# Ten of a mixer's weight units get their low parts from GpSimd instead of VectorE

### What is the reference?

```python
p = h @ mix_w_in[i]
qkv, z, beta_logit, a_logit, glu_in, gates = jnp.split(p, SPLITS, axis=-1)
y_a = gated_deltanet(qkv, z, ...)      # solves (I + A) sol = rhs in chunks of 64 tokens
y_b = conformer_conv(glu_in, ...)      # has a depthwise convolution of 31 taps
g_a, g_b = jnp.split(jax.nn.sigmoid(gates), 2, axis=-1)
y = (g_a * y_a + g_b * y_b) @ mix_w_out[i]
```

### Which lines change?

In each tile of a mixer five units are left out of VectorE's list, ten in a mixer: units 6 to 10 and 14 to 18, counted from the first unit of the gates. GpSimd makes their low parts, between the tile's roots of the keys and its roots of the outputs, and who waits for a low part waits for the right engine's signal. VectorE's tables change: one unit's turn comes ahead of the first step; the first tile's units and taps move between steps; in each tile's second group two pairs of taps stand behind the first exponent's input. ScalarE's table has one side step inside the levels that stood after them before.

```diff
+def pooled_units(units):
+    first = [n for n, u in enumerate(units) if u[0] == "R" and u[1] == "mix_w_in" and u[3:5] == (0, 4112 + 2048)]
+    return [[n + 6 + 8 * t + k for t in range(NT) for k in range(NS_IN)] for n in first]
...
-ACT_STEPS_AT = (later_first(SIDE_AT[:-8] + [1, 0, 1, 1, 0, 1, 1, 0], FIRST_ACT) * (NT - 1)
-                + later_first(SIDE_AT_END[:-8] + [1, 0, 1, 1, 0, 0, 0, 0], FIRST_ACT))
-DVE_UNITS_AT = ([0, 1, 0, 0, 0, 1, 1, 2, 0, 1, 0, 1] + [0] * _LEVELS + [1, 0, 1, 0, 0, 0, 0, 0]
+_ONE = [0, 0, 0, 0, 0, 0, 1, 0] + [0] * (_LEVELS - 8)
+ACT_STEPS_AT = ((FIRST_ACT + _ONE + [0, 0, 1, 1, 0, 1, 1, 0]) * (NT - 1)
+                + FIRST_ACT + _ONE + [0, 0, 1, 1, 0, 0, 0, 0])
+DVE_UNITS_AT = ([0, 0, 0, 1, 0, 1, 1, 1, 0, 1, 0, 1] + [0] * _LEVELS + [1, 0, 1, 0, 0, 0, 0, 0]
                 + [0, 1, 0, 0, 0, 1, 1, 1, 0, 1, 0, 1] + [0] * _LEVELS + [1, 0, 1, 0, 0, 0, 0, 0])
-TAPS_FIRST = [0, 0, 0, 0, 0, 0, 1, 2, 0, 0, 1, 0]
-TAPS_NEXT = [0, 0, 0, 0, 0, 0, 3, 3, 0, 0, 1, 0]
+TAPS_FIRST = [0, 0, 0, 0, 0, 0, 2, 3, 0, 0, 1, 0]
+TAPS_NEXT = [0, 0, 0, 0, 0, 0, 2, 3, 0, 0, 1, 0]
...
+        def low_part(u):
+            if u in BY_POOL:
+                return when("w_lo_pool", u)
+            return sg.sem("w_lo"), u + 1 - sum(n <= u for n in BY_POOL)
...
-                    sp.wait_ge(sg.sem("w_lo"), BEFORE[u] + 1)
+                    sp.wait_ge(*low_part(BEFORE[u]))
...
-                pe.wait_ge(sg.sem("w_lo"), u + 1)
+                pe.wait_ge(*low_part(u))
...
                     made[0] += 1
+                    if u in BY_POOL:
+                        continue
...
                 ins.then_inc(*up("dif_min", key))
+                if g:
+                    next(taps[0])
+                    next(taps[0])
                 dve.wait_ge(*when("head_square", (key, 1)))
...
+                weights(1)
                 for n, _ in enumerate(pairs(lambda t, g: group(tag, t, g, step))):
...
+            def unit_low(u):
+                s = SLOT[u]
+                wd = unit_width(UNITS[u])
+                pool.wait_ge(*when("w_hi", u))
+                nc.gpsimd.tensor_tensor(lo_of(s)[:, 0:wd], raw_of(s)[:, 0:wd], hi_of(s).bitcast(F32)[:, 0:wd],
+                                        ALU.subtract).then_inc(*up("w_lo_pool", u))
+
             def mixer(tag, i):
                 for t in range(NT):
                     for g in range(GROUPS):
                         root(("g", (tag, t, g)), GROUP, gate[:, 10 + g, 20:24])
+                    for u in POOLED[i][t * NS_IN:(t + 1) * NS_IN]:
+                        unit_low(u)
                     for g in range(GROUPS):
                         root(("o", (tag, t, g)), GROUP, gate[:, 10 + g, 28:32])
```

More of the change, by code:

```diff
@@ L352, in emit @@
     NARROW = narrow_units(UNITS)
+    POOLED = pooled_units(UNITS)
+    BY_POOL = {u for mix in POOLED for u in mix}
     COLS, ROWS = column_layout(), row_layout()
```

### Where does the old version spend its time?

The page is one execution under the profiler, slowest core; times in us unless marked ns, Lnnn a source line. Parts: engine busy times, 40 slices in busy tenths (PEclk is TensorE's granted clock), DMA queues, the critical chain, the costliest instruction groups (busy, mean ns, idle before and its releaser), DMA issues.

```text
span 2794.0 us, 37930 instructions
## 1 busy us (share of the span) xinstructions
PE 2738.5 (98%) x15116; PEld 2359.8 (84%) x15116; DVE 1960.5 (70%) x2814; ACT 1496.9 (54%) x2243; POOL 71.2 (3%) x99
## 2 busy tenths in 40 slices
PE   8999999999999999999999999999999999999999
PEld 7879998888888799988888888888888888887887
DVE  5557999965565679998655875676657675677655
ACT  6544755655555557555555544464445454464543
POOL 0000000000000000000000000000000000000000
PEclk9999999999999999999999999999999999999999
DMA  8544421565465444215655445553655555543662
GB/s 301 188 151 160 169 85 34 200 207 188 151 218 189 163 139 152 70 64 200 227 188 189 141 165 192 178 194 111 213 191 174 204 199 191 192 154 108 209 195 82
DMA packets 127808, 470.01 MB, mean 168 GB/s; under 512 B 14494, under 2 KB 14654, under 8 KB 126480
## 3 DMA queue, kind: packets, MB, share of 16 engines
q1 hardware_dynamic: 124560, 453.08, 47.4%
q0 software_dynamic: 3072, 14.51, 1.5%
HBM read 466.48 MB, written 1.05 MB: 167 GB/s over the span
## 4 chain that ended last, share of the span: by engine, by line
PE 80%; DVE 15%; ACT 3%; issue 2%; POOL 1%; DMA 0%; SPq 0%; POOLq 0%; DVEq 0%; ACTq 0%
PE ps L632 77%; DVE w_lo_part L2111 4%; DVE conv_acc L2364 2%; DVE hc L2442 2%; PE ps L859 1%; PE ps L709 1%; PE ps L1158 1%; DVE wx_lo_part L2111 1%; DVE h_part L2144 0%; DVE x_res L2334 0%; DVE zs L2574 0%; POOL gdn_gate L2929 0%; DMA w_raw<-in_weights 0%; POOL stats L2929 0%; DVE x_res L2276 0%
## 5 line engine op out<-in xcount | busy, mean ns | idle before, releaser
L2111 DVE TENSOR_TENSOR w_lo_part<-w_raw,w_hi_part 128x1024 fp32r<-128x1024 f32 x459 | 549.9, 1215 | 228.1 <-ACT w_hi_part L1542 226.3
L632 PE MATMUL ps<-w_hi_part,h_part 128*128 128x512 f32 x1976 | 654.3, 396 | 12.1 <-DVE h_part L2144 4.3
L1542 ACT ACTIVATE w_hi_part<-w_raw 128x1024 fp32r<-128x1024 f32 x459 | 477.7, 1055 | 303.4 <-PE ps L632 302.8
L632 PEld LDWEIGHTS ps<-w_hi_part,h_part 128*128 128x128 f32 x1976 | 370.3, 188 | 95.3 <-issue 7.0
L632 PE MATMUL ps<-h_part,w_hi_part 128*128 128x256 f32 (+2 forms) x2008 | 405.7, 317 | 0.0
L632 PE MATMUL ps<-w_lo_part,h_part 128*128 128x512 f32 x988 | 385.2, 390 | 0.0
L2111 DVE TENSOR_TENSOR wx_lo_part<-wx_raw,wx_hi_part 128x1024 fp32r<-128x1024 f32 x222 | 267.6, 1218 | 161.3 <-ACT wx_hi_part L1542 159.9
L632 PE MATMUL ps<-wx_hi_part,h_part 128*128 128x512 f32 x1064 | 352.0, 393 | 2.7 <-issue 2.0
L632 PEld LDWEIGHTS ps<-h_part,w_hi_part 128*128 128x128 f32 (+1 forms) x2008 | 325.8, 189 | 23.5 <-issue 1.5
L1542 ACT ACTIVATE wx_hi_part<-wx_raw 128x1024 fp32r<-128x1024 f32 x222 | 232.0, 1055 | 203.6 <-PE ps L632 201.8
L632 PE MATMUL ps<-h_part,w_lo_part 128*128 128x256 f32 (+1 forms) x1312 | 282.7, 282 | 0.0
(11 more groups left out here) (436 smaller groups left out, 4186.9 us busy)
## 6 DMA issues: line engine op xcount, KB each, us to landing
w_raw<-in_weights SPq DMA_DIRECT2D x569, 512.0 KB, 3.9
wx_raw<-in_weights SPq DMA_DIRECT2D x288, 512.0 KB, 4.1
row<-in_rows POOLq DMA_DIRECT2D x8, 1024.0 KB, 5.1
row<-in_rows POOLq DMA_DIRECT2D x8, 512.0 KB, 4.0
const<-in_const SPq DMA_DIRECT2D x1, 1088.0 KB, 7.2
x_res<-in_x SPq DMA_DIRECT2D x2, 512.0 KB, 5.5
ple_p<-in_p POOLq DMA_DIRECT2D x4, 256.0 KB, 5.0
out<-x_res SPq DMA_DIRECT2D x2, 512.0 KB, 2.6
```

Of the source, the lines that this page charges most:

```text
L632: return nc.tensor.matmul(out, lhsT, rhs_, start=start, stop=stop, skip_group_check=True)
L1542: A(hi_of(s)[:, 0:wd], raw_of(s)[:, 0:wd], ACT.Copy).then_inc(*up("w_hi", u))
L2111: V.tensor_tensor(lo_of(s)[:, 0:wd], raw_of(s)[:, 0:wd], hi[:, 0:wd], ALU.subtract).then_inc(*up("w_lo", u))
```

### How long did it take before?

| | |
|---|---|
| time, median of 3 runs | 2796.92 us (2794.86 to 2796.95) |
| the profiled execution: time, span | 2795.81 us, 2794.0 us |
| TensorE (PE) busy | 2738.5 us, 98% |
| VectorE (DVE) busy | 1960.5 us, 70% |
| ScalarE (ACT) busy | 1496.9 us, 54% |
| GpSimd (POOL) busy | 71.2 us, 3% |
| low parts of one kind of unit, VectorE, L2111 `w_lo_part` | 459 instructions, 549.9 us, mean 1215 ns |
| taps, VectorE, L2442 `hc` | 480 instructions, 199.2 us, mean 476 ns |
| granted TensorE clock | 1.00 over the span |

### Faster or slower?

Change in run time: +0.8%.

The changed kernel takes 2818.66 us (median of 4 runs, 2817.55 to 2821.88), the kernel before 2796.93 us: the ratio is 1.008, with a 95% interval of 1.0068 to 1.0092. It is 21.7 us slower. The profiled execution has a span of 2816.6 us (2794.0 before). VectorE is left with 20 instructions fewer (2794, was 2814), and yet is busy for 1974.5 us (1960.5 before); GpSimd's busy time goes from 71.2 to 123.5 us.

What follows compares the result with a forecast made beforehand. The prediction took TensorE to bound the kernel, with VectorE costing only the gaps it causes. Closing them could save 7.6 us, of which about 6 us was counted on from 2796.93 us: 2791 us, between 2784 and 2801.

Steps and rivals of the forecast that it cites:

- TensorE's gaps ahead of the levels can close: Ahead of both tiles' doubling levels: three TensorE gaps released by VectorE can close, 3.8 us per mixer, 7.6 us in all.
- GpSimd has time for it: Ahead of the levels: four units' high parts are there before, and TensorE multiplies these units only after the levels.
- taps and units in new places cost little: In VectorE's program: two tap pairs, about 0.8 us each, fill idle 2.29 and 1.63 us; added work is less than removed.
- about 6 us of the 7.6 us would be left after interference: Whole kernel: about 6 us of the 7.6 us from closed gaps was counted on, with GpSimd-VectorE interference speaking against it.
- the other side: 20 GpSimd subtractions each delay VectorE's two-input work about 1 us, half hidden: near 2803 us; slower by over 0.2%: 0.18.

### Why was the prediction wrong?

It forecast 2791 us, and 2784 to 2801 us as the range; the kernel took 2818.66 us.

**The main cause.** GpSimd's subtraction of two SBUF tiles and VectorE's instructions with two SBUF inputs keep each other waiting. A subtraction is 2.53 us of GpSimd, and VectorE loses up to 2.1 us of it (with all subtractions put into the doubling levels, the stretch of a tile that follows its preparation, six taps took 4.56 us instead of 2.46 us). With the subtractions replaced by fills that write the same tiles for 2.9 us and read nothing, the kernel took 2788.97 us; with the subtractions 2818.66 us. That is 29.7 us for 20 subtractions, 1.5 us each, more than the 1.14 us that a low part costs VectorE from start to start. The work was not moved to an idle engine: VectorE waited for it instead of doing it.

**That TensorE's gaps ahead of the levels can close, 3.8 us in each mixer, 7.6 us in all: right.** With GpSimd reading nothing, the kernel was 7.7 us faster than before. In the second mixer the two preparations shrank by 3.96 us. That the total comes so close to 7.6 us is partly luck: the outputs, 1.1 us shorter, and the second tile's levels, 1.0 us longer, cancel. The relief is there, and the reads cost four times as much.

**That GpSimd has time for it: right, and beside the point.** No wait of another engine for one of its low parts shows in the trace. What it cost was VectorE's time, not its own.

**That taps and units in new places cost little: right.** With the tables changed and all low parts back at VectorE, the time was 2796.45 us, ratio 1.0002.

**That about 6 us of the 7.6 us would be left after interference: this step failed.** It put the cost of the interference at some 1.6 us in all, though it named the exclusion of the two engines; the runs showed 29.7 us. The trace of before had shown one side: GpSimd's root of 128x4 grew from 1.01 to 1.91 us beside VectorE's low part. I took it for a sign that GpSimd gives way, since no row showed VectorE's wait, and gave the case of a VectorE held up by 1 us a subtraction, 2803 us, as the other side only. (Its own sum does not give that time: 20 us of which half is hidden are 10 us, 2807 us.) But a root is short, and a long read had never run there. The exclusion works both ways, and in the traces who starts first keeps the other waiting: a low part of 1.22 us held a root of 1 us up by 0.9 us, and a subtraction of 2.53 us held VectorE's next product up by 2.1 us. The size of that other side was off too. VectorE's 2794 instructions were busy for 1974.5 us with the subtractions and for 1942.1 us with the fills, 32.4 us or 1.6 us a subtraction. Nothing like half of it was hidden: 29.7 of the 32.4 us reached the kernel's time, against a relief of 7.7 us.

The Trainium skill has the rule in "SBUF — State Buffer", "Who interferes with whom": a VectorE instruction with two SBUF inputs contends with a GpSimd instruction that reads SBUF, not with one that only writes it. The runs agree on both halves: a 128x512 product of two SBUF tiles took 2.83 us beside a subtraction and 0.68 us beside a fill, and one with an input in PSUM took 0.69 us beside a subtraction.

**What the prediction did not have: the clock.** In the second mixer TensorE's granted clock fell after it had stood still for 2.27 us and again for 2.27 and 0.61 us, to 0.50 in 4 us of the second tile. Eight matmuls that take 1.16 us took 2.07 us. Its share of the loss is small. In the first tile it cost nothing that shows: the preparation lasted 29.07 us in both mixers, though the clock fell there in the second mixer only. In the second tile it fell in both. From the last masked product of the preparation to the first product of the levels took 3.95 us in each mixer, against 3.20 us with the fills; and in the first mixer the levels behind took 26.54 us, against 25.86 us. I estimate from these differences some 2.2 us in the two mixers, of the 29.7 us between subtractions and fills. Nor is it needed for a loss: with the subtractions moved into the levels, the clock stayed at 1.00 through the second mixer, and the kernel took 2824.08 us.

**Left open.** Whether a GpSimd instruction with one SBUF input holds VectorE up as much, and whether shorter subtractions would cost less, was not tried. Nor is it shown why two TENSOR_SCALAR with one SBUF tile as input were held up too, to 2.11 us beside a subtraction and 2.23 us beside fills, from 0.73 us.

### What carries over to other kernels?

In this kernel GpSimd's subtractions cost nothing only beside VectorE's products with one input in PSUM (0.69 us with a subtraction running and without). VectorE's instructions with two SBUF inputs waited for them, and so did two TENSOR_SCALAR with a single one. Before moving a two-input operation to GpSimd, list what VectorE does meanwhile: each long read can cost VectorE most of its length (up to 2.1 of 2.53 us), here 1.5 us of the kernel's time for each 1.14 us of VectorE's. Here a short GpSimd row that grew beside VectorE's two-input row (a root, from 1.01 to 1.91 us) was the sign of an exclusion whose other side showed up only once GpSimd's rows got long.

### What had not been expected of the hardware

- The wait was long: beside a 2.53 us subtraction six taps of 2.46 us took 4.56 us, and products of 0.69 us took up to 2.83 us.
- A fill by GpSimd of 128x1024 (0.95 us), which reads nothing, left two-input instructions alone, but two TENSOR_SCALAR of 128x256 with a single SBUF tile as input took 2.23 us beside fills instead of 0.73 us. Beside a subtraction such a pair took 2.11 us. The Trainium skill ("SBUF — State Buffer", "Who interferes with whom") counts `tensor_scalar` among the operations that can enter modes in which they contend with GpSimd; which mode these ran in, no run here shows.
- TensorE's clock fell after some gaps of over two microseconds and not after others: in the first mixer a gap of 2.24 us, in the first tile's preparation, left it at 1.00; in the second mixer one of 2.27 us at the same place was followed by 0.69 in the window of 4 us in which it ended and 0.89 in the next.
